# Half of the sample batches' key pages turned by VectorE in 32x32 blocks, their scores made of 64 tiled products

**Profile.** How to read it: one execution, slowest core, us unless ns; L and a number is a source line. 1 busy time by engine, 2 the same in 40 slices (tenths; PEclk the granted TensorE clock), 3 DMA queues, 4 the chain that set the end, 5 groups by cost and what they waited for, 6 DMA issues and landing times. The chain is left out here.

```text
span 1472.3 us, 27828 instructions
## 1 busy us (share of the span) xinstructions
PE 1429.3 (97%) x10614; PEld 1301.8 (88%) x10644; DVE 895.1 (61%) x1603; ACT 462.9 (31%) x916; POOL 522.2 (35%) x548
## 2 busy tenths in 40 slices
PE   8999999999999999999989999998989999998999
PEld 8988999999999999999957777767988998888897
DVE  5348632699999999910066666566974565138222
ACT  5336433122224111001155656563015312333000
POOL 6522152335452331735122222222663354225030
PEclk9999999999999999999999999999999999999999
DMA  7021152122324232221097788866035542223011
GB/s 234 6 84 47 50 147 84 47 85 78 118 90 149 87 105 93 84 86 62 1 334 243 245 291 297 295 227 228 2 95 170 185 157 89 91 79 111 33 37 43
DMA packets 116933, 183.59 MB, mean 125 GB/s; under 512 B 24961, under 2 KB 75202, under 8 KB 116802
## 3 DMA queue, kind: packets, MB, share of 16 engines
q1 hardware_dynamic: 100930, 146.16, 29.5%
q0 software_dynamic: 11264, 34.61, 7.0%
q10 hardware_dynamic: 4608, 1.05, 0.3%
HBM read 147.95 MB, written 33.83 MB: 123 GB/s over the span
## 5 line engine op out<-in xcount | busy, mean ns | idle before, releaser
L1171 PE MATMUL PS<-hn_hi,w_two 128*128 128x384 f32 (+1 forms) x1632 | 396.1, 326 | 0.0
L1171 PEld LDWEIGHTS PS<-hn_hi,w_two 128*128 128x128 f32 x1632 | 287.7, 188 | 0.0
L1171 PE MATMUL PS<-hn_lo,w_two 128*128 128x384 f32 (+1 forms) x816 | 266.2, 326 | 0.0
L2118 DVE TENSOR_SCALAR_CACHE_REDUCE buf<-buf,buf 128x384 f32<-128x384 f32 (+6 forms) x224 | 243.4, 1153 | 1.1
L987 POOL CAST w_two<-buf 128x2048 fp32r<-128x2048 f32 (+2 forms) x43 | 75.3, 1752 | 417.0 <-DMA buf<-in_w_in_dram 147.7
L993 POOL TENSOR_TENSOR w_two<-buf,w_two 128x512 fp32r<-128x512 f32 (+1 forms) x153 | 219.3, 1462 | 3.6
L1171 PEld LDWEIGHTS PS<-hn_lo,w_two 128*128 128x128 f32 x816 | 153.2, 188 | 0.0
L754 POOL DMA_DIRECT2D buf<-in_cache_v_dram x128 | 71.7, 560 | 225.6 <-PE PS L1427 119.3
L2175 DVE CUSTOM_DVE_ANT_0 buf<-PS,buf 128x1024 f32<-128x1024 f32 (+7 forms) x64 | 48.2, 755 | 147.5 <-PE PS L1353 129.4
L1883 ACT ACTIVATE buf<-PS 128x512 f32<-128x512 f32 (+4 forms) x200 | 96.3, 503 | 111.2 <-PE PS L1383 70.6
L1597 PE MATMUL PS<-w_two,mix_hi 128*128 128x256 f32 (+1 forms) x352 | 118.8, 337 | 5.7 <-POOL w_two L993 4.7
(11 more groups left out here) (305 smaller groups left out, 2780.7 us busy)
## 6 DMA issues: line engine op xcount, KB each, us to landing
buf<-in_cache_k_dram SPq DMA_DIRECT2D x128, 256.0 KB, 4.6
buf<-in_cache_v_dram POOLq DMA_DIRECT2D x128, 256.0 KB, 4.8
buf<-in_w_in_dram SPq DMA_DIRECT2D x26, 1024.0 KB, 5.9
gates_scratch<-buf SPq DMA_DIRECT2D x40, 544.0 KB, 3.0
buf<-gates_scratch SPq DMA_DIRECT2D x40, 544.0 KB, 4.8
buf<-in_x_prompt_dram SPq DMA_DIRECT2D x16, 512.0 KB, 4.1
out_dram<-buf SPq DMA_DIRECT2D x20, 256.0 KB, 2.1
out_dram<-buf SPq DMA_DIRECT2D x2, 2048.0 KB, 7.9
```

Of the source, the lines that this page charges most:

```text
L1171: last = mm(ps[0:min(w, P), 512 * j:512 * j + tn], wt[:, k, P * half:min(w, P * half + P)], xt_[:, k, t0:t0 + tn], start=m == 0, stop=m == ...
L2118: run(V.tensor_scalar(marks[j][0:r], v, t, None, op, ALU.add, accum_out=CN[0:r, j:j + 1]), ch, wait=j == NJ - 1)
```

**Timings so far.**

- Median of three runs: 1474.13 us (1472.64 to 1474.2)
- Profiled execution: 1473.96 us, span 1472.3 us
- TensorE matmul busy: 1429.3 us (97%)
- VectorE busy: 895.1 us (61%)
- ScalarE busy: 462.9 us (31%)
- GpSimd busy: 522.2 us (35%)
- Granted TensorE clock, mean: 0.994 of full speed

**Computes.**

```python
phys = page_table[bidx, pidx // PAGE_SIZE]
k_sel = jnp.where(in_past, ck[phys, off], k_new[bidx, nidx])
v_sel = jnp.where(in_past, cv[phys, off], v_new[bidx, nidx])
s = jnp.einsum('bthd,btkhd->bthk', q, k_sel) * (HEAD_DIM ** -0.5)   # 8 heads of 64
s = jnp.where(valid[:, :, None, :], s, -jnp.inf)
p = jax.nn.softmax(s, axis=-1)
out = jnp.einsum('bthk,btkhd->bthd', p, v_sel)
```

**Modification.** Sample batches 1, 3, 5 and 7 are handled in another way. A VectorE instruction (step U) turns each of their key pages in 32x32 blocks from the loaded page into an SBUF area `KP`, with no PSUM bank and no copy. There, partition group a of 32 holds 32 tokens' worth of columns of each page, with 32 dimensions on its partitions. The scores of a batch are then 4 mask products and 64 products with 32 rows, 16 query columns (two heads, one of them zero in each product) and 512 keys, 16 for each of four PSUM banks. They run in one go in the rounds 7, 15, 23 and 29, which have five ring banks; VectorE takes all scores of the batch out in step Z. The query operand `Qr` is built by VectorE at the first turned page. Even batches keep the old steps. ScalarE now copies three of four turned pages of these, VectorE one. The shares of the sample work are weighed by the kind of step, page loads follow the new order, and the loads of `hk` and `hq` for the next stage all wait for the scores of batch 7, because `KP` lies where they go.

```diff
+        S_BATCH, S_ROUNDS = [1, 3, 5, 7], [7, 15, 23, 29]
+        def smp_part(n):
...
+                for g in range(NPG):
+                    out.insert(upto * (g + 1) // NPG + g, ("U", b, g))
...
+            if m in S_ROUNDS:
+                n = S_ROUNDS.index(m)
+                b = S_BATCH[n]
+                plan += [("Q", m, 0), ("R", 2 * m, 0), ("A", m - 2, 0)] + turns(2 * m - 2) + [("R", 2 * m + 1, 0)]
+                plan += [("S", b, x) for x in range(n_pch)]
+                plan += [("E", 2 * m, 0), ("E", 2 * m + 1, 0), ("N", 2 * m, 0), ("N", 2 * m + 1, 0)]
+                plan += [("Z", b, 0), ("X", b, 0)] + turns(2 * m - 1)
+                left_, to_give, shares_left = smp_part(n + 1), 0, 8 * (ends[n + 1] - m) - 3
+                some(5)
+                continue
...
-            dve = kind == "S" or (kind == "K" and x % 2) or (kind == "T" and x) or kind == "O"
+            dve = kind == "S" or (kind == "K" and x % 4 == 3) or (kind == "T" and x) or kind == "O"
...
+            sp.wait_ge(sem("ring2_full"), ring_no["S", S_BATCH[-1], 3] + 1)
+            for h in range(HH):
+                sp.dma_start(hk[:, h, :], gates_d[slab["hk"] + h]).then_inc(sem("hg_rows"), 16)
+                sp.dma_start(hq[:, h, :], gates_d[slab["hq"] + h]).then_inc(sem("hg_rows"), 16)
...
+                elif kind == "S" and b in S_BATCH and x < 4:
...
+                    o = [ring2(("S", b, a_)) for a_ in range(4)]
+                    for a_ in range(4):
+                        mm(o[a_].rearrange("p (g i) -> p g i", g=NPG),
+                           sel_b[:, b, :, :, :].rearrange("p k h q -> p (k h q)"), by_group(mb_s, a_),
+                           start=True, stop=False, skip_group_check=True)
+                    pe.wait_ge(sem("kpages_turned"), turned_no["U", b, NPG - 1] + 1)
...
+                    for h in range(2):
+                        for u in range(2):
+                            for a_ in range(4):
+                                rows = slice(32 * a_, 32 * a_ + 32)
+                                for k in range(HP):
+                                    d0 = P * k + HD * h + 32 * u
+                                    last = mm(o[a_][32 * k:32 * k + 16].rearrange("p (g i) -> p g i", g=NPG),
+                                              Qr[S_BATCH.index(b)][rows, k, h, u, :, :].rearrange("p x q -> p (x q)"),
+                                              KP[rows, :, d0:d0 + 32], start=False, stop=True, skip_group_check=True)
+                                if (h, u) == (1, 1):
+                                    last.then_inc(sem("ring2_full"), 1)
...
+            def group_queries():
+
+                for q_ in Qr:
+                    run(V.memset(q_, 0.0), ch, wait=q_ is Qr[-1])
+                for q_, b_ in zip(Qr, S_BATCH):
+                    for h in range(2):
+                        for u in range(2):
+                            r0 = 64 * h + 32 * u
+                            src = qT[r0:r0 + 32, :, SEQ + TS * b_:SEQ + TS * b_ + TS]
+                            for a_ in range(4):
+                                final = (b_, h, u, a_) == (S_BATCH[-1], 1, 1, 3)
+                                run(V.tensor_copy(q_[32 * a_:32 * a_ + 32, :, h, u, h, :], src),
+                                    sem("queries_spread") if final else ch, wait=False)
...
+                elif kind == "U":
+                    n = page_no[e]
+                    dve.wait_ge(sem(f"kpage_load{n % NKP}"), 16 * (n // NKP + 1))
+                    if x == 0 and b > S_BATCH[0]:
+                        dve.wait_ge(sem("ring2_full"), ring_no["S", b - 2, 3] + 1)
+                    run(V.transpose(KP[:, x, :], kpage[n % NKP]), sem("kpages_turned"), wait=False)
+                    if (b, x) == (S_BATCH[0], 0):
+                        group_queries()
+                elif kind == "Z":
+                    for x_ in range(n_pch):
+                        ring_copy(dve, run, V.tensor_copy, ("S", b, x_))
```

More of the change, by code:

```diff
@@ L231, in hybrid_layer @@
         smx, srs, (snm, sri) = xf(8), xf(2), [xf(1) for _ in range(2)]
-        n_near = (Z - Y - 3 * SEQ - 2 * SEQ - 2 * HP * 512 - PTC * 512 - SK - P - 28) // AW
+        n_near = (Z - Y - 3 * SEQ - 2 * SEQ - 2 * HP * 512 - PTC * 512 - SK - P - 28 - HP * 64) // AW
         near = [xf(AW) for _ in range(n_near)]
@@ L240, in hybrid_layer @@
         assert 4 * NKP <= 4 * NPG and NVP >= 8 and NVP % 2 == 0
+        KP = at(HN)(NPG * AW).rearrange("p (g w) -> p g w", g=NPG)
+        xh = at(HN + NPG * AW)
+        Qr = [place(HP * 64).rearrange("p (k e u x q) -> p k e u x q", k=HP, e=2, u=2, x=2) for place in (xh, xh, xv, xf)]
+        assert NPG * AW + 2 * HP * 64 <= KD * NT
         Qz = at(WORDS - HP * BS * 32)(HP * BS * 32).rearrange("p (k b h q) -> p k b h q", k=HP, b=BS, h=4)
@@ L578, in hybrid_layer @@
         n_pch = (NPB + 3) // 4
[L579 to L592, removed]
@@ L593, in hybrid_layer, with key_part, value_part @@
-        smp_plan += [("O", BS - 1, 0)]
+        S_BATCH, S_ROUNDS = [1, 3, 5, 7], [7, 15, 23, 29]
+        def key_part(b, first, end):
+            return [("K", b, g) for g in range(first, end)] if b < BS else []
+        def value_part(b, c):
+            return [("P", b, c)] + ([("V", b, c - 1)] if c else []) + ([("V", b, c)] if c == n_pch - 1 else [])
+        def smp_part(n):
+            b = S_BATCH[n - 1] + 2 if n else S_BATCH[0]
+            if n:
+                out = key_part(b - 1, 4, 8) + [("X", b - 2, 1)]
+                for c in range(n_pch):
+                    out += key_part(b - 1, 4 * c, 4 * c + 4) if c in (2, 3) else []
+                    out += value_part(b - 2, c) + ([("O", b - 3, 0)] if c == 0 and b >= 3 else [])
+                    out += [("S", b - 1, c)] if b - 1 < BS else []
+                out.append(("M", b - 2, 0))
+            else:
+                out = []
+                for c in range(4):
+                    out += key_part(0, 4 * c, 4 * c + 4) + ([("S", 0, c - 1)] if c else [])
+                out += [("S", 0, 3), ("S", 0, 4)]
+            if b < BS:
+                at_least = [] if n else out[:6]
+                out = out[len(at_least):] + [("X", b - 1, 0)] + key_part(b + 1, 0, 2) + [("X", b - 1, 1)]
+                out += key_part(b + 1, 2, 4) + ([("O", b - 2, 0)] if b >= 2 else [])
+                for c in range(n_pch):
+                    out += value_part(b - 1, c)
+                out.append(("M", b - 1, 0))
+                upto = out.index(("P", b - 1, 3))
+                for g in range(NPG):
+                    out.insert(upto * (g + 1) // NPG + g, ("U", b, g))
+                out = at_least + out
+            return out
@@ L595, in turns, with weight @@
+        WEIGHT = {"K": 10, "U": 6, "P": 10, "S": 15, "V": 20, "O": 3, "M": 0, "X": 0}
+        def weight(e):
+            return 5 if e[2] == 4 and e[0] in "SV" else WEIGHT[e[0]]
         def turns(n):
@@ L599, in hybrid_layer @@
         plan = []
-        n_smp = sum(e[0] not in "MX" for e in smp_plan)
-        given = [0, 0]
+        left_, to_give, shares_left = smp_part(0), 0, 0
         def some(share):
[L605 to L609, removed]
+            nonlocal to_give, shares_left
+            to_give += sum(weight(e) for e in left_) * min(1, share / shares_left)
+            shares_left -= share
+            while left_ and (weight(left_[0]) <= to_give or not shares_left):
+                to_give -= weight(left_[0])
+                plan.append(left_.pop(0))
+        ends = S_ROUNDS + [NM]
+        shares_left = 8 * ends[0]
         for m in range(NM + 2):
             now = m < NM
+            before = 1 <= m <= NM
+            if m in S_ROUNDS:
+                n = S_ROUNDS.index(m)
+                b = S_BATCH[n]
+                assert not left_ and not shares_left
+                plan += [("Q", m, 0), ("R", 2 * m, 0), ("A", m - 2, 0)] + turns(2 * m - 2) + [("R", 2 * m + 1, 0)]
[5 more added lines that the diff above has]
+                continue
             plan += [("Q", m, 0), ("R", 2 * m, 0)] if now else []
             plan += [("A", m - 2, 0)] if m >= 2 else []
-            before = 1 <= m <= NM
             if m > NM:
@@ L618, in hybrid_layer @@
             plan += [("R", 2 * m + 1, 0)] if now else []
-            some(2)
+            if now:
+                some(2)
             plan += [("E", 2 * m, 0)] if now else []
-            some(1)
+            if now:
+                some(1)
             plan += [("E", 2 * m + 1, 0)] if now else []
             plan += turns(2 * m - 1) if before else []
-            some(2)
+            if now:
+                some(2)
             plan += [("N", 2 * m, 0), ("N", 2 * m + 1, 0)] if now else []
-            some(3)
-        assert given[1] == len(smp_plan)
+            if now:
+                some(3)
+        assert not left_
+        plan.append(("O", BS - 1, 0))
+        smp_plan = [e for e in plan if e[0] in "KUSPVOMX"]
+        page_order = [e for e in plan if e[0] in "KU"]
```

(43 more changed lines are left out.)

**Predicted.** It took TensorE to set the pace, until DMA or a new wait binds. Terms: -33.5 + 4 (tiled products) + 10 + 4 + 3 + 2 = -10.5 us, hence 1463 us, between 1446 and 1482, faster with chance 0.75.

**Outcome.** Slower: a run takes 1.4% more time than it did.

The changed kernel takes 1496.07 us (median; 1493.79 to 1498.88) against 1473.48 us for the kernel before: a ratio of 1.0143, 95% interval 1.0121 to 1.0164.

The account below looks back on a forecast made before the run.

Parts of the forecast that it names:

- TensorE sets the pace: In two 40 us stretches TensorE is busy over 38.9 us, so removing its work shortens the kernel until DMA or waits bind.
- 19 us on waits and DMA together: Terms added to the sum: 10 us short rounds, 4 us query copies, 3 us late rows, 2 us DMA.
- 33.5 us saved: Attention stage: transposes of half the key pages removed from TensorE, half of 67.1 us at 0.52 us a page.
- 64 small products overlap sixteen ways: Tiled score products: a batch costs the old 4.3 us; 1 us a batch allowed, 4 in all.
- One reading on the way: Row groups overlap too: eight records of 64-row products take 1.56 us, little over 1.5 times the 1.06 us of column strips.
- The strongest way to the other side: Four row groups run one after another: 52 us more against 33.5 saved, ending near 1502 us; slower overall given 0.16.
- 10 us for four short rounds: TensorE finds the ring full of scores VectorE drains at 0.69 us each, about 2.5 us a round.
- 4 us for the query copies: Start of the stage: 68 small VectorE instructions building the spread queries hold it up about 4 us.
- 3 us for the late rows of the next stage: Query and key rows of the next stage load only after round 29, costing about 3 us.
- 2 us for DMA: Same pages in less time: a 0.85 share over a stage shorter by a tenth is near full, costing 2 us.

**Why the prediction was wrong.**

**The main cause.** The kernel forecast at 1463 us took 1496.07 us. The transposes that the change takes off TensorE were worth less than half of the 33.5 us forecast, and the new steps brought waits, and a lower clock behind waits, that cost more than that. In the attention stage TensorE's idle time rose by 32.3 us, from 13.0 to 45.3 us, and its busy time fell by 10.9 us only.

What the transposes were worth: with three quarters of them left out of the kernel before and nothing put in their place, it took 10.5 us less, so all of them would bring some 14 us (an estimate: 10.5 x 4/3). TensorE's records of transposes fell by 20.1 us there, and its idle time in the stage rose by 9.0 us, since part of the transposes had filled time in which other engines finished.

Why busy time fell so little: the change takes 31.9 us of transpose records away (67.1 to 35.2 us). But in the changed kernel the granted clock is at the lower level in five stretches of the stage, each behind waits, and in the kernel before in one. Cut into 60 equal windows, the stage's busy time times what the granted clock lacks of full speed adds up to 9.4 us, against 1.4 us before; that is an estimate of what the clock cost. Up to another 4.1 us are records alone: the sixteen mask products of the tiled batches all have one, while of the 32 such products before only 2 do.

Four of the new losses were taken away, one on top of the other or together:

- The 64 small copies that build the spread queries stand in one block in VectorE's queue, 13.47 us long (0.21 us each), and TensorE is idle for 12.4 us behind it. With the copies spread over the turned pages the kernel took 1489.33 us, 6.7 us less. TensorE then waits 7.0 us for key pages where it had waited 1.3 us, so part of the block seems to have hidden that wait.
- In each of the four short rounds the ring is full of scores that VectorE takes out at 0.69 us a bank. With 64 of 512 scores taken out the kernel went from 1489.33 to 1481.44 us, 2.0 us a round.
- ScalarE's exponentials over a batch's scores, 1.18 us each, stand in its queue ahead of the copies for which TensorE then waits. Cut to 64 of 1056 columns they brought 7 us more, 1481.44 to 1474.39 us. TensorE's listed waits for ScalarE fell from 15.7 to 8.8 us with it. The same cut in the kernel before brought nothing (ratio 0.9992), so there other work covers them. That this work is the transposes is not shown: with three quarters of those also left out of the kernel before, the cut took the time from 1463.1 to 1462.64 us, too little to tell.
- The first rounds ask for batch 1's pages beside batch 0's. With the copies spread, DMA gives 319 GB/s in the first 40 us, as in the kernel before, but TensorE does 28.98 us of work in that time in place of 35.50. With those pages cut to a quarter the median fell by 3.7 us, which is not clear of its interval.

With the copies, the drains and the exponentials eased, the changed kernel is level with the one before (ratio 0.9990, 0.9978 to 1.0002). What is still missing there lies partly behind the stage, by its trace. The stage itself takes 271.6 us, 4.1 us less than the 275.7 us of the kernel before. But from its end to the first value transposes of the next stage (L1463 before, L1544 here) it takes 17.7 us in place of 11.1 us. The last output step of the sample work, which the change puts last, comes late, as it does in the changed kernel (13.8 us there); VectorE then waits 2.8 us for rows that DMA brings from scratch memory, and TensorE 4.8 us for VectorE:

```profile
734.50:1006.10 271.60, 250.84 (x3296) 167.60 (x3296) 182.08 (x524) 138.69 (x345) 70.47 (x128) 0.97 0.84 276
1008.71 3.75 DVE L2305 TENSOR_TENSOR buf<-buf 128x2176 f32<-128x2176 f32 x2 [2.79 <-DMA buf<-gates_scratch]
1013.90 10.14 PE L1534 MATMUL PS<-buf,buf 128*128 128x128 f32 x64 [4.82 <-DVE buf L2329]
1023.88 0.60 PE L1544 MATMUL PS<-buf,buf 128*128 128x128 f32 x4
```

So what the stage gains, the start of the next one takes. No run moved the rows alone, and the rest of the estimated 14 us is not accounted for. Nor was the new order of the steps run apart from the tiled products, or ScalarE's larger share of the remaining page copies (three of four), which came with the change.

**Step by step.**

- TensorE sets the pace, so work removed there shortens the kernel. This is the step that failed. It was read from TensorE being busy for 38.9 of 40 us. That share says that TensorE had work in hand, not that nothing else was due at the same moment. The prediction did allow for a new wait, but its sum put 19 us on waits and DMA together. Three quarters of the transposes that the change removes, left out with nothing in their place, took 20.1 us from the group and 10.5 us from the time.
- 33.5 us saved, the term of the sum that was furthest off: some 14 us by that run. The size was too large even if TensorE had set the pace. A group's busy time counts overlapping ends: in the kernel before twelve transposes, three pages, take 1.31 us from their start to the start of the next step (802.07 to 803.38), 0.44 us a page and not 0.52, so 64 pages are worth 28 us at best.

```profile
802.07 1.47 PE L1391 MATMUL PS<-buf,buf 128*128 128x128 f32 x12
803.38 0.62 PE L1414 MATMUL PS<-buf,buf 128*128 128x128 f32 x4
```

- 64 small products overlap sixteen ways, and a batch costs about 4.3 us. Right: 128 records in 4.41 us, the same in all four batches of the changed kernel. (One reading on the way was a little off: 1.56 us are 1.47 times 1.06 us, not over 1.5 times. Nothing hangs on it.) The strongest way to the other side, four row groups one after another and 1502 us, came near the time by another road; its mechanism did not occur. The Trainium skill, TensorEngine Tiling (Array Packing), section Key Properties, says that different tiles can load weights and multiply in parallel; the 4.41 us here agree. The Trainium skill, TensorEngine Tiling (Array Packing), section PSUM Bottleneck, warns that after a speedup by tiling the copy out of PSUM may become the bottleneck. Here the copies do hold TensorE up, 2.0 us a short round by the run with shorter copies, though the tiled products took no less than the untiled ones (17.6 and 17.1 us): it is their four banks coming full together.
- 10 us for four short rounds. About right: the drains alone are 7.9 us.
- 4 us for the query copies. Too small: a block of 14.6 us with its memsets: they were priced at about 0.06 us each and took 0.21 us. The gain from spreading them was smaller than the block, 6.7 us.
- 3 us for the late rows of the next stage. The number is near, by luck: from the start of that stage to its first value transposes it takes 13.8 us (1034.82 to 1048.61) where it took 11.1 us (1013.49 to 1024.63). But in the changed kernel VectorE goes on to the rows right behind the output step (1034.37 and 1034.48), without a wait for them; it is that step, put last, that comes late. The rows bind only once other waits are eased: VectorE then waited 2.8 us for them, and 5.9 us where the output step was moved ahead as well.
- 2 us for DMA. Not where it was put: DMA's share over the stage was 0.77, against 0.79 before. What shows is a wait for pages in the first 40 us, and what that costs is not settled (the 3.7 us above).
- Left out: ScalarE. No term was given to it, since it copies less than before; but it takes its steps in the order of the plan, and what matters is what stands ahead of a copy: the 7 us of the exponentials. The length of VectorE's turns, which might have been blamed, costs nothing that shows: with 48 of the 64 cut from 0.705 to 0.205 us the time did not move (1489.33 and 1490.39 us). Left out as well: the clock, some 8 us by the estimate above.

**What to carry to other kernels.**

A busy share of 97% does not price a removal: look, at each place from which work goes, at what the engine would wait for next, and take the smaller number; here half of the removed time was no saving even with nothing added. Price a group by the distance from its start to the start of the next step, since busy time counts overlapping ends. Small one-off instructions are best spread between the steps that others wait for (6.7 us here), and results that finish together need as many buffers free again as they fill (2.0 us a round here).

**What the runs showed of the hardware that was not expected.**

- 32x32 copies of float32 on VectorE take 0.21 us each in a row (64 in 13.47 us), and a turn of 128x32 takes 0.205 us where 128x512, sixteen times as many elements, takes 0.70 us.
- Behind waits TensorE's clock was granted at the lower of its two levels, so a wait can cost more than its own length. In the changed kernel, behind 12.4 us of idle time, eight transposes took 1.94 us at a granted clock of 0.50; with the query copies spread, behind a wait of 3.44 us, eight took 1.97 us; elsewhere eight take 1.09 us. Shorter waits close together were followed by it too: behind two of 1.01 and 1.04 us (857 to 860 us of the changed kernel's span) the clock was at 0.50 from 861 to 863 us.
